# A decoder layer on one core: other PSUM banks for the first FFN's operand blocks, and two changes of order

## What was changed

Three places are changed. In the first FFN (f = 0) the late blocks of all four p go round the banks 4 to 7, where those of p = 0 and 1 had 4, 5, 6, 7 and then bank 0 or 1; the wait of the second product's halves for those two blocks goes with it, and VectorE makes the low part of the third product's weights and the next weight sum ahead of the last five late blocks. In the second FFN GpSimd waits ahead of its third set of sums until tile 7's LayerNorm shift is done. In the last group, head 3's GroupNorm stands behind the first half of the state update in the list of stages.

```diff
@@ def build_timeline
-    s += [first[0], quick[0], ("B", 2), ("PVQ", 3), first[1], quick[1], ("GN", 3)] + su(3, 0) + [first[2], quick[2]] + su(3, 1)
+    s += [first[0], quick[0], ("B", 2), ("PVQ", 3), first[1], quick[1]] + su(3, 0) + [("GN", 3), first[2], quick[2]] + su(3, 1)
@@
-def block_bank(ci, p):
+def block_bank(f, ci, p):
 
     if ci in EARLY:
         return E_BANKS[(2 * p + ci) % 4]
     i = LATE.index(ci)
-    if p < 2:
+    if f and p < 2:
         return L_BANKS[i] if i < 4 else p
     return L_BANKS[(5 * p + i) % 4]
@@ GpSimd, def combos
                 elif f:
                     pool.wait_ge(piece_used, NPIECES - 2)
+                if f and p == 2:
+                    wait_affine(pool, 1, 7)
                 for t in (p, p + 4):
@@ VectorE, def ffn
                 w_sum(f, 0, 0)
                 late(f, 2)
-                late(f, 3)
-                w_lo(f, 0, 2)
-                sample_combos(f)
-                first_gate(f)
-                w_sum(f, 0, 1)
+                if f:
+                    late(f, 3)
+                    w_lo(f, 0, 2)
+                    sample_combos(f)
+                    first_gate(f)
+                    w_sum(f, 0, 1)
+                else:
+                    w_lo(f, 0, 2)
+                    w_sum(f, 0, 1)
+                    late(f, 3)
+                    sample_combos(f)
+                    first_gate(f)
@@ TensorE, def first_half
-                if i == 1:
+                if f and i == 1:
                     pe.wait_ge(xb_lo, blocks_made(f, LATE[4], half))
...
```

More of the change, by code:

```diff
@@ L219, in bank_freed @@
     n = block_place(f, ci, p)
-    same = [m for m, (c2, p2) in enumerate(block_order(f)[:n]) if block_bank(c2, p2) == block_bank(ci, p)]
+    same = [m for m, (c2, p2) in enumerate(block_order(f)[:n]) if block_bank(f, c2, p2) == block_bank(f, ci, p)]
     return 28 * f + same[-1] + 1 if same else 0
@@ L897, in early @@
                     act.wait_ge(xb_done, blocks_made(f, ci, p))
-                    copy(xc_cols(xc_hi[ci], p), quad(block_bank(ci, p)), xb_hi)
+                    copy(xc_cols(xc_hi[ci], p), quad(block_bank(f, ci, p)), xb_hi)
             def late(f, p):
@@ L1292, in block_lo @@
                 dve.wait_ge(xb_hi, blocks_made(f, ci, p))
-                tt(xc_cols(xc_lo[ci], p), quad(block_bank(ci, p)), fr(xc_cols(xc_hi[ci], p)), ALU.subtract)\
+                tt(xc_cols(xc_lo[ci], p), quad(block_bank(f, ci, p)), fr(xc_cols(xc_hi[ci], p)), ALU.subtract)\
                     .then_inc(xb_lo, 1)
@@ L1991, in block @@
                 src = block_source(ci, p)
-                b = block_bank(ci, p) * BANK
+                b = block_bank(f, ci, p) * BANK
                 for k in range(4):
```

## The program it belongs to

```python
def layer_norm(x, g, b):
    mu = jnp.mean(x, axis=-1, keepdims=True)
    xc = x - mu
    return xc * lax.rsqrt(jnp.mean(xc * xc, axis=-1, keepdims=True) + LN_EPS) * g + b

def group_norm(o):
    oc = o - jnp.mean(o, axis=-1, keepdims=True)
    return oc * lax.rsqrt(jnp.mean(oc * oc, axis=-1, keepdims=True) + GN_EPS)

def swiglu(x, wi, wo):
    g, u = jnp.split(x @ wi, 2, axis=-1)
    return (jax.nn.silu(g) * u) @ wo

def retention(q, k, v, state0, chunk):
    ...
    def step(R, inp):
        qi, ki, vi = inp
        inner = jnp.einsum('bhid,bhjd->bhij', qi, ki) * decay_mask
        o = jnp.einsum('bhij,bhje->bhie', inner, vi) + jnp.einsum('bhid,bhde->bhie', qi * q_decay, R)
        R = R * chunk_decay + jnp.einsum('bhjd,bhje->bhde', ki * k_decay, vi)
        return R, o
    ...

def trunk_layer(x, pos, attn_fn, ret_state0, ret_chunk, ln_g, ln_b, ffn_wi, ffn_wo, w_in, sinks, w_br_attn, w_br_ret, w_o):
    x = layer_norm(DEEPNORM_ALPHA * x + 0.5 * swiglu(x, ffn_wi[0], ffn_wo[0]), ln_g[0], ln_b[0])
    ...
    o_r, new_state = retention(q_r, k_r, v_r, ret_state0, ret_chunk)
    o_r = group_norm(o_r).reshape(B, S, RV_W).astype(x.dtype) * jax.nn.silu(g_r)
    merged = jax.nn.sigmoid(gate_a) * (o_a @ w_br_attn) + jax.nn.sigmoid(gate_b) * (o_r @ w_br_ret)
    x = layer_norm(DEEPNORM_ALPHA * x + merged @ w_o, ln_g[1], ln_b[1])
    x = layer_norm(DEEPNORM_ALPHA * x + 0.5 * swiglu(x, ffn_wi[1], ffn_wo[1]), ln_g[2], ln_b[2])
    return x, new_k, new_v, new_state
```

## Baseline

| | before |
|---|---|
| time, median of 3 runs | 2473.34 us |
| the profiled execution's own time | 2472.9 us |
| its span | 2471.0 us |
| TensorE matmul busy (PE) | 2420.0 us, 98% |
| VectorE busy (DVE) | 1657.6 us, 67% |
| ScalarE busy (ACT) | 904.5 us, 37% |
| GpSimd busy (POOL) | 205.1 us, 8% |
| mean granted TensorE clock | 0.993 |
| chain that ended last | PE 89%, DVE 6%, ACT 2%, issue 1%, DMA 1% |

### Its profile

How to read it: one execution, slowest core, us unless ns; L and a number is a source line. 1 busy time by engine, 2 the same in 40 slices (tenths; PEclk the granted TensorE clock), 3 DMA queues, 4 the chain that set the end, 5 groups by cost and what they waited for, 6 DMA issues and landing times.

```text
span 2471.0 us, 31882 instructions
## 1 busy us (share of the span) xinstructions
PE 2420.0 (98%) x12701; PEld 2071.4 (84%) x12701; DVE 1657.6 (67%) x2282; ACT 904.5 (37%) x1303; POOL 205.1 (8%) x296
## 2 busy tenths in 40 slices
PE   7999999999999999999999999999899999999997
PEld 6888888887878899989999878888788888888885
DVE  6656566656787666676666867577856566665788
ACT  4222222233354335533347333273422222224343
POOL 3000000000021010000100111202300000000011
PEclk9999999999999999999999999999999999999999
DMA  3232222167444334343342445433222222327643
GB/s 130 77 110 98 94 99 86 73 209 239 137 144 137 111 94 116 103 120 94 110 126 79 146 142 168 153 103 138 66 91 98 94 98 86 107 82 238 196 145 124
DMA packets 225571, 300.09 MB, mean 121 GB/s; under 512 B 13392, under 2 KB 166272, under 8 KB 222592
## 3 DMA queue, kind: packets, MB, share of 16 engines
q1 hardware_dynamic: 211792, 240.43, 31.1%
q0 software_dynamic: 13056, 56.48, 6.2%
q10 hardware_dynamic: 576, 1.15, 0.1%
HBM read 243.81 MB, written 55.18 MB: 121 GB/s over the span
## 4 chain that ended last, share of the span: by engine, by line
PE 89%; DVE 6%; ACT 2%; issue 1%; DMA 1%; POOL 0%; SPq 0%; DVEq 0%; ACTq 0%
PE ps L1964 25%; PE ps L1966 25%; PE ps L1965 25%; PE ps L2061 2%; PE ps L2060 2%; DVE w_lo L489 1%; PE ps L2140 1%; PE ps L1994 1%; PE ps L2141 1%; PE ps L2071 1%; PE ps L2305 1%; ACT w_hi L483 1%; DMA b_raw<-in_ffn_wo 1%; PE ps L2440 1%; PE ps L2417 1%
## 5 line engine op out<-in xcount | busy, mean ns | idle before, releaser
L1964 PE MATMUL ps<-xc_hi,u_hi 128*128 128x512 f32 x1232 | 483.6, 392 | 4.3 <-DVE u_lo L1334 4.3
L1965 PE MATMUL ps<-xc_lo,u_hi 128*128 128x512 f32 x1232 | 480.6, 390 | 0.0
L1966 PE MATMUL ps<-xc_hi,u_lo 128*128 128x512 f32 x1232 | 480.2, 390 | 0.0
L489 DVE TENSOR_TENSOR w_lo<-raw,w_hi 128x1024 fp32r<-128x1024 f32 x198 | 238.8, 1221 | 121.4 <-ACT w_hi L483 121.2
L1964 PEld LDWEIGHTS ps<-xc_hi,u_hi 128*128 128x128 f32 x1232 | 232.0, 188 | 50.4 <-issue 4.5
L1966 PEld LDWEIGHTS ps<-xc_hi,u_lo 128*128 128x128 f32 x1232 | 231.5, 188 | 49.3
L1965 PEld LDWEIGHTS ps<-xc_lo,u_hi 128*128 128x128 f32 x1232 | 232.0, 188 | 45.0
L483 ACT ACTIVATE w_hi<-raw 128x1024 fp32r<-128x1024 f32 x198 | 205.5, 1054 | 162.6 <-PE ps L1966 102.0
L1964 PE MATMUL ps<-b_hi,h_hi 128*128 128x512 f32 x616 | 242.0, 393 | 2.6 <-DVE b_lo L1375 2.6
L1966 PE MATMUL ps<-b_hi,h_lo 128*128 128x512 f32 x616 | 239.9, 389 | 0.0
L1965 PE MATMUL ps<-b_lo,h_hi 128*128 128x512 f32 x616 | 239.8, 389 | 0.0
(11 more groups left out here) (322 smaller groups left out, 4594.5 us busy)
## 6 DMA issues: line engine op xcount, KB each, us to landing
raw<-in_w_in SPq DMA_DIRECT2D x90, 512.0 KB, 3.8
wa<-in_ffn_wi SPq DMA_DIRECT2D x88, 512.0 KB, 3.9
h_raw<-h_spill SPq DMA_DIRECT2D x154, 256.0 KB, 2.8
h_spill<-tm POOLq DMA_DIRECT2D x22, 1024.0 KB, 4.2
b_raw<-in_ffn_wo SPq DMA_DIRECT2D x66, 256.0 KB, 3.7
raw<-in_w_in SPq DMA_DIRECT2D x96, 128.0 KB, 2.5
raw<-in_w_in SPq DMA_DIRECT2D x48, 256.0 KB, 3.1
raw<-in_w_br_ret SPq DMA_DIRECT2D x24, 512.0 KB, 4.3
```

Of the source, the lines that this page charges most:

```text
L489: nc.vector.tensor_tensor(wslot(n, True), raw[:, s * D:(s + 1) * D], fr(wslot(n, False)), ALU.subtract).then_inc(lo_ready, 1)
L1964: mm(out, a_hi, b_hi, start=first, stop=False)
L1965: mm(out, a_hi, b_lo, start=False, stop=False)
L1966: return mm(out, a_lo, b_hi, start=False, stop=last)
```

## Forecast, written ahead of the run

The prediction took TensorE, busy for 98% of the span, to bound the kernel. Its terms, 4 us (first FFN), 2.8 us (second FFN) and 2.3 us (state update), sum to 9.1 us, giving 2464.2 us, within 2460.5 to 2469.5.

## On the chip

The kernel now needs 0.54% less time.

The changed kernel takes 2457.82 us (median of 5, 2457.02 to 2461.99) against 2473.34 us before: ratio 0.9946, 95% interval 0.9935 to 0.9958, so 0.54% or 13.4 us less by the ratio and 15.5 us by the medians. The forecast was 2464.2 us with a range down to 2460.5: the way was right, the gain was larger than its range allows.

What follows compares the result with a forecast made beforehand.

Steps and rivals of the forecast that it cites:

- the term for the first FFN: First FFN: late blocks' start some 3 us earlier by new banks, about 1.2 us more at the head's end, together about 4 us.
- can only win where TensorE waits: Whole kernel: TensorE is busy for 98% of the span, so gains come only from its waits, at three places.
- The start of the second late group: First FFN, second pair's late blocks: 3.30 us wait for bank 4; starting in bank 5 comes some 3 us earlier.
- The wait ahead of the third product: End of first FFN's head: 2.24 us wait for a weight split; using VectorE's idle time takes about 1.2 us off.
- Second FFN: Tile 7's shift falls from 4.86 to 1.2 us with GpSimd held back; part is given back, leaving 2.8 us.
- State update: First half's update put ahead of GroupNorm: TensorE's 1.52 us wait goes and the clock's dip shrinks, 2.3 us.
- The strongest way to the other side: Both FFNs: shifted GpSimd sums starve VectorE's weight splits, delaying last transposes and clock; about 2476 us; slower by over 0.2%: 0.05.

## Review

### Why the forecast had the right way and too small a size

The main cause of the measured gain is the first FFN's bank order: with it alone the first half-size matrix product starts at 20.98 us after the span's start, not at 25.3 to 27.5 as in four profiles with the old banks, and the time is 2465.93 us against 2472.12 us on the same chip. The whole change took the time from 2473.34 to 2457.82 us, where 2464.2 us had been forecast and 2460.5 us was the lower end.

The step that failed is the term for the first FFN, "Together about 4 us", and with it the premise that the change "can only win where TensorE waits": TensorE's busy time fell too, by 7.8 us over the whole kernel. Timed apart, the new banks gave 5.7 us where some 3 were forecast, and VectorE's new order 2.7 us where 1.2 were; the two other places gave 5.2 us of the 5.1 forecast for them. The interval of the banks' 5.7 us is wide (2.2 to 9.4), so it is the profiles that show the excess. In the two traces the head of the first FFN (its transposes and first two products) with the third product gave 8.8 us, of which some 1.7 us are chance: the step behind the third product starts at 52.31 us in the profile of before, at 50.52 and 50.61 us in two others with the old banks and order, and at 43.50 us in that of the changed kernel. The two halves of the term fared differently.

- *The start of the second late group, forecast at some 3 us.* The second late group is the 20 transposes of the second token pair's five late blocks. The forecast saw its wait of 3.30 us for a bank, and of that wait it was right: with TensorE kept artificially busy in the waits, so that its clock was up, the old banks still started the first product 3.8 us later than the new banks alone (24.81 against 20.98 us), of which 3.0 us are left once a later start and a slower first group in that execution are taken off. It left out two things. The smaller is a wait of 1.41 us ahead of the early blocks of p = 2, for a bank that a late block had taken; it fell to 0.24 us. The larger is TensorE's own time between the waits: from the first late group to the first product the waits fell by 2.65 us, but the 56 transposes of the stretch took 11.95 us before and 7.09 us after, at some 0.22 and 0.12 us each, because TensorE's clock, which had its lower level (1.2 GHz) up to some 26 us before, now had the upper one (2.4 GHz). The mean granted clock of 24 to 26 us before was 0.50, behind the wait of 3.30 us.
- *Whether that clock is the banks' doing.* In part. In four profiles with the old banks and their waits left idle, the second late group's 20 transposes took 4.0 us once and 4.5 us three times, also in those where the clock had been up a few us earlier; in three with the new banks it ran at the upper level; and with the old banks and added matmuls in the waits they took 2.4 us. So the waits hold the clock down, and in the profiles 1.6 to 2.1 us go with them. In the measured time this does not show: with the added matmuls the kernel took 2472.12 us against 2472.27 us on the same chip, an interval from 2.5 us less to 2.2 us more. The first late group is another matter: it ran at the upper level in the changed kernel's trace (16 transposes in 2.23 us) and at the lower one in that of before (3.62 us), but also at the upper one in two runs with the old banks (1.91 us). What it makes of the 8.8 us is therefore a difference between two executions and not the change. What decides it was not found: eight matmuls added ahead of the first transpose moved neither the median (2471.53 against 2472.12 us) nor the spread of the changed kernel.
- *The wait ahead of the third product, forecast at 1.2 us.* It went from 2.24 to 1.02 us, 1.2 us as forecast, and did so with VectorE's order changed alone. That run gained 2.7 us by its ratio (0.5 to 5.2). What it has above the 1.2 us fits a clock that did not fall behind the shorter wait: from the third product to the next step it took 2.9 us in that profile, where the kernel before took 4.2 us. But the changed kernel's profile, with the same short wait, took 4.4 us, so this part is not paid every time.

The Trainium skill, page "TensorE: Matmul & The Clock Gate", section "What's actually happening", says that TensorE's array is throttled by default and that activity releases it. The traces agree: in all six profiles without matmuls added ahead of them the first eight transposes took 1.97 us, against 1.09 us for eight at the upper level, and matmuls in the waits brought the second late group to 0.12 us each with the same banks.

*Second FFN, forecast at 2.8 us.* Right, as a mechanism and in size. VectorE's shift of tile 7 fell from 4.86 to 1.23 us once GpSimd waited for it, and the time from the start of the last early transposes to the third product fell from 41.67 to 38.87 us. In all three profiles that have this change it is 38.83 to 38.87 us, in the five without it 41.63 to 41.84. The expected give-back is there: a weight split behind the shift took 2.05 us in place of 1.21, since the delayed sums now overlap it, and TensorE waits 1.47 us for it where it did not before. The Trainium skill, page "SBUF — State Buffer", section "Who interferes with whom", says that a VectorE instruction with two SBUF inputs contends with a GpSimd instruction that reads SBUF; the shift is one, and the trace agrees, as its 3.6 us went when the sums were held back.

*State update, forecast at 2.3 us.* Right within what clock and chance allow. Its second half waited 1.52 us for the first half's update, which stood behind the GroupNorm on VectorE; put ahead, it waits for nothing. The distance between its two halves fell from 6.36 to 4.78 us, 1.6 us. The two traces differ by 3.1 us there because TensorE's clock dipped behind the old wait in that of before (granted 0.76 over the next 7 us) and not in that of after. With the old order the dip stood in three of five profiles, with the new one in none of three, so the forecast's guess that it would shrink was sound, but its 1.5 us is not paid every time.

The strongest way to the other side, later GpSimd sums starving VectorE and holding up the last transposes, came only in small. Weight operations of VectorE that overlap sums take 1.8 to 2.3 us in place of 1.2, in the first head both before and after the change, but GpSimd's sums of the first FFN ended at 30.5 us, ahead of the blocks that needed them, from 34.7 us on, and those of the second at 1737.3 us, ahead of 1738.3 us.

What stays open: the interval of the whole change is 10.4 to 16.1 us, as executions of either kernel differ by 5 us and more. The profiles show the clock falling at one place in one execution and not in the next, by some 1.5 us a time (behind the third product and behind the state update), which could make such a spread; that it does was not shown. How the 5.7 us of the banks divide between the order of the banks and the clock is read from single profiles only.

### What to carry to other kernels

A wait of TensorE, as those of 2 to 3.7 us here, between short pieces of work can cost more than its length, as the pieces behind it ran at half the clock; add their slow part to the price of the wait (here 4.5 us against 2.4 us for 20 transposes). To price such a stretch, compare its mean time per instruction with the same instruction elsewhere on the page before summing up the waits. And when a buffer is handed round, follow for each user the engine queue that stands ahead of its release: before the change the block in the bank had its high part at 21.25 us, but the low part that frees the bank began only at 22.38 us, behind a weight split on VectorE.

### What the runs showed of the hardware

- The granted clock in the profile's rows is 1.00 from the start of the span although TensorE runs at its lower level there: before, 4 to 20 us have 1.00 with transposes of 0.22 us each, as long as those at 24 to 26 us with 0.50. The rise from that first level is not in the column either; only the time per instruction shows it.
- A VectorE operation that begins 0.06 us ahead of GpSimd's sums did not get through first: it took 4.86 us, over the length of three sums of 1.27 us, and the fourth sum then took 2.13 us. In the changed kernel's first head both engines lost: sums of 2.25 to 2.27 us in place of 1.27, beside weight operations of VectorE of 1.95 to 2.31 us in place of 1.2.
- Eight matmuls ahead of the first transposes raised the clock early, but behind TensorE's next waits, of 0.7 to 1.6 us each, it was lost again (granted 0.68 at 8 to 12 us with the old banks, 0.50 with the new ones).
